# Fourier mixing and gated FFN on one core: four units' products ahead of the shift patch, and eight shift2 units beside the first up products

**Profiler page.** The page is one execution under the profiler, slowest core; times in us unless marked ns, Lnnn a source line. Parts: engine busy times, 40 slices in busy tenths (PEclk is TensorE's granted clock), DMA queues, the critical chain, the costliest instruction groups (busy, mean ns, idle before and its releaser), DMA issues.

```text
span 1635.7 us, 18429 instructions
## 1 busy us (share of the span) xinstructions
PE 1581.6 (97%) x7025; PEld 1230.4 (75%) x7025; DVE 1270.5 (78%) x1182; ACT 549.3 (34%) x668; POOL 17.8 (1%) x32
## 2 busy tenths in 40 slices
PE   5999989999999999999999999999999999999997
PEld 4663333788888888888888888888888888888875
DVE  6758998868888888877777777777777777777878
ACT  5320112553333333333333333333333333333332
POOL 0000000100000000000000000000000000000000
PEclk9999999999999999999999999999999999999998
DMA  8999997724444444333333333333333333332352
GB/s 336 363 411 412 410 398 280 306 78 154 155 154 155 154 155 154 129 104 103 103 103 103 103 103 103 103 103 103 103 103 102 103 102 104 102 104 102 105 204 103
DMA packets 97035, 272.71 MB, mean 167 GB/s; under 512 B 4388, under 2 KB 5716, under 8 KB 85076
## 3 DMA queue, kind: packets, MB, share of 16 engines
q1 hardware_dynamic: 93664, 249.91, 42.5%
q0 software_dynamic: 3184, 22.14, 3.8%
q10 hardware_dynamic: 144, 0.07, 0.0%
HBM read 263.71 MB, written 8.39 MB: 166 GB/s over the span
## 4 chain that ended last, share of the span: by engine, by line
PE 82%; DVE 12%; DMA 2%; issue 2%; ACT 1%; SPq 0%; DVEq 0%; ACTq 0%
PE banks L1371 16%; PE banks L1372 16%; PE banks L1373 16%; PE banks L1708 11%; PE banks L1712 11%; PE banks L1710 11%; DVE acc_s L869 2%; DVE acc_a L869 2%; DVE acc_b L1070 1%; DVE mixw L967 1%; DMA raw<-in_w_ada 1%; DMA xres<-in_x 1%; DVE stp L1210 1%; PE banks L1389 1%; DMA raw<-in_w_ffn_out 1%
## 5 line engine op out<-in xcount | busy, mean ns | idle before, releaser
L1210 DVE TENSOR_TENSOR stp<-raw,stp 128x1024 fp32r<-128x1024 f32 x330 | 402.1, 1223 | 156.2 <-ACT stp L736 153.7
L736 ACT ACTIVATE stp<-raw 128x1024 fp32r<-128x1024 f32 x330 | 343.1, 1054 | 521.6 <-PE banks L1373 231.3
L1371 PE MATMUL banks<-acts,stp 128*128 128x512 f32 x1024 | 400.4, 391 | 0.2 <-DVE acts L1147 0.2
L1372 PE MATMUL banks<-acts,stp 128*128 128x512 f32 x1024 | 398.9, 390 | 0.0
L1373 PE MATMUL banks<-acts,stp 128*128 128x512 f32 x1024 | 398.9, 390 | 0.0
L1708 PE MATMUL banks<-stp,hid 128*128 128x512 f32 x840 | 326.9, 389 | 0.3 <-DVE stp L1210 0.3
L1712 PE MATMUL banks<-stp,hid 128*128 128x512 f32 x840 | 326.8, 389 | 0.0
L1710 PE MATMUL banks<-stp,hid 128*128 128x512 f32 x840 | 326.8, 389 | 0.0
L1231 DVE TENSOR_TENSOR dacc<-dacc,banks 128x1024 f32<-128x1024 f32 x202 | 245.6, 1216 | 14.3 <-PE banks L1712 14.3
L1371 PEld LDWEIGHTS banks<-acts,stp 128*128 128x128 f32 x1024 | 192.5, 188 | 40.5 <-DVE acts L1147 0.6
L1373 PEld LDWEIGHTS banks<-acts,stp 128*128 128x128 f32 x1024 | 192.5, 188 | 40.2
(11 more groups left out here) (203 smaller groups left out, 1243.0 us busy)
## 6 DMA issues: line engine op xcount, KB each, us to landing
raw<-in_w_ffn_in SPq DMA_DIRECT2D x64, 1024.0 KB, 7.3
raw<-in_w_ffn_out SPq DMA_DIRECT2D x64, 1024.0 KB, 5.1
raw<-in_w_ada SPq DMA_DIRECT2D x52, 1024.0 KB, 8.5
spare<-in_w_ada SPq DMA_DIRECT2D x28, 1024.0 KB, 12.7
mixw<-in_w_mix SPq DMA_DIRECT2D x16, 1024.0 KB, 15.2
gate_w<-in_w_ada POOLq DMA_DIRECT2D x16, 1024.0 KB, 5.3
xres<-in_x SPq DMA_DIRECT2D x4, 1024.0 KB, 11.7
xmix_d<-xres POOLq DMA_DIRECT2D x4, 1024.0 KB, 11.5
```

Of the source, the lines that this page charges most:

```text
L736: nc.scalar.activation(stp[:, slot, 0, :, :], source.rearrange("p (a n) -> p a n", a=2), ACT.Copy).then_inc(w_hi, 1)
L1210: nc.vector.tensor_tensor(stp[:, slot, 1, :, :], source.rearrange("p (a n) -> p a n", a=2), stp[:, slot, 0, :, :].bitcast(F32), ALU.subtra ...
L1371: nc.tensor.matmul(bank, w_hi_ap, m_hi, start=first, stop=False)
L1372: nc.tensor.matmul(bank, w_hi_ap, m_lo, start=False, stop=False)
```

**Old kernel.**

- median of 3 runs: 1641.08 us (1639.21 to 1641.23)
- profiled execution: 1637.52 us, span 1635.7 us
- PE busy over the span: 97%
- DVE busy over the span: 78%
- PE, 128x512 even products (L1503): 128 of them, mean 654 ns
- PE, 128x512 odd products (L1513): 128 of them, mean 599 ns
- 150 to 200 us: PE 47.40 us busy, DVE 49.00 us, DMA share 1.03, 410 GB/s
- 300 to 350 us: PE 50.00 us busy, DVE 32.05 us, DMA share 0.50, 186 GB/s

**Reference program.**

```python
mod_x = (silu(c) @ w_ada[0] + b_ada[0])[:, None, :]
sh1, sc1, ga1, sh2, sc2, ga2 = jnp.split(mod_x, 6, axis=-1)
hx = _rmsnorm(x, g_norm_mix[0]) * (1 + sc1) + sh1
# fourier_mix: four groups of 512 columns, FFT over tokens and over the columns of a group
f = jnp.fft.fftn(hx.reshape(b, n, 4, d // 4), axes=(1, 3), norm='ortho').real
x = x + ga1 * (f.reshape(b, n, d) @ fno_w_out[0])
h2 = _rmsnorm(x, g_norm_ffn[0]) * (1 + sc2) + sh2
x = x + ga2 * (jnp.square(jax.nn.relu(h2 @ w_ffn_in[0])) @ w_ffn_out[0])
return _rmsnorm(x, g_final)
```

**Modification.**

- The even products no longer wait for the patch. Column 0 of `fe` stays unpatched; the missing part goes into the small rows (`w_rows`, 16 copies for each of the two tokens of a tile), and `row_end` adds them with four products, not two.
- TensorE therefore runs the full products of units 0 to 3 between the steps of the shift, and their row products behind it. The row sums of d = 0 get bank 7, and `row_end(0)` moves into unit 4.
- `mix_sums` runs two units ahead of the runs of matrix-vector products (`SUMS_LEAD`). Mix units 4 and 5 are loaded into two of the spare slots, and the loads of the first two mix units move ahead of the last four shift units.
- The product that summed the shift by group over 16 k-tiles of 32 columns becomes two reductions on VectorE and four products of 2 columns.
- Eight `shift2` units, not ten, run ahead of the mix's end, so eight, not six, run beside the first up products. The five late scale units are loaded ahead of the first two up units.

```diff
+    SUMS_LEAD = 2
...
-    early_shift2 = 10
+    early_shift2 = 8
...
-    between = [3, 2, 3, 3, 3, 2] + [2] * 6 + [3] * 3 + [LATE]
+    between = [1, 3, 3, 3, 3, 3] + [3, 2, 2, 3, 3, 2, 2, 2] + [0, LATE]
...
-    runs, mix_after = [], []
-    for i, w in enumerate(mix_units):
+    runs, mix_after = [], [len(units) - 2 * SHIFT_LAST, len(units) - SHIFT_LAST]
+    for i in range(len(mix_units)):
...
-        mix_after.append(len(units) - SHIFT_LAST * (i == 0))
-        units += [("up", 0), ("up", 1)] * (i == len(mix_units) - 1) + runs[-1]
+        if i + SUMS_LEAD < len(mix_units):
+            mix_after.append(len(units))
+        units += runs[-1]
+    units += [("up", 0), ("up", 1)]
...
-    COMBINE0 = 5
-    UPDATED = [7, 9, 13]
-    AHEAD = UPDATED[-1] + 1
+    COMBINED = [4, 8, 12]
+    UPDATED = [6, 9, 13]
+    SPARE_MIX = (MIX_SLOTS, MIX_SLOTS + 1)
...
             mix_sums(0)
-            shift_vector()
+            mix_sums(1)
...
-            for n in range(MU):
-                if 1 <= n < AHEAD:
-                    mix_sums(n)
+            for n in range(MU - 1):
                 if n == 0:
-                    run_gemvs(0, 0, 2)
+                    run_gemvs(0)
+                    shift_vector()
+                if n + SUMS_LEAD < MU:
+                    mix_sums(n + SUMS_LEAD)
+                if n == 1:
+                    run_gemvs(1, 0, 2)
                     shift_token()
-                    run_gemvs(0, 2)
-                elif n < AHEAD:
+                    run_gemvs(1, 2)
+                elif n >= 2:
                     run_gemvs(n)
...
-                for k in range(DT):
-                    mm = nc.tensor.matmul(banks[0:FIRSTS, 4, 0:32], pick[:, GROUPS - 1 - k // GT:GROUPS - 1 - k // GT + FIRSTS], shift32[:, k, :],
-                                          start=(k == 0), stop=(k == DT - 1))
+                pe.wait_ge(shift_ready, 4)
+                for g in range(GROUPS):
+                    mm = nc.tensor.matmul(banks[0:FIRSTS, 4, 0:2], pick[:, GROUPS - 1 - g:GROUPS - 1 - g + FIRSTS],
+                                          group_sums[:, :, g], start=(g == 0), stop=(g == GROUPS - 1))
...
-                    mm = nc.tensor.matmul(banks[0:1, 4 * (d % 2) + 2, HALF * half:HALF * (half + 1)],
-                                          pair_of[:, half:half + 1], row_parts[:, :], start=False, stop=True,
-                                          skip_group_check=True)
-                return mm
+                    for odd in range(2):
+                        c = 2 * half + odd
+                        mm = nc.tensor.matmul(banks[0:1, 4 * (d % 2) + 2 * odd, HALF * half:HALF * (half + 1)],
+                                              pair_of[:, c:c + 1], row_parts[:, :], start=False, stop=True,
+                                              skip_group_check=True)
+                return mm.then_inc(pair_sum if d == DB - 1 else block_done, 1)
...
+            gemv_rows(SHIFT1, shift_tiles[0])
+            pe.wait_ge(f_done, 2 * F_TILES)
+            pe.wait_ge(f_zero, 1)
+            pe.wait_ge(w_lo, 1)
+            products(0)
+            gemv_rows(SHIFT1, shift_tiles[1])
+            pe.wait_ge(gemv_step, SCALE1_STEPS + SHIFT1_STEPS)
+            add_share(5, acc_a).then_inc(shift_added, 1)
+            pe.wait_ge(w_lo, 2)
+            products(1, (0,))
+            turn_rows(1, 7)
+            products(1, (1,))
+            transform_shift()
+            pe.wait_ge(w_lo, 3)
+            products(2)
+            turn_rows(2, 7, FT)
+            pe.wait_ge(w_lo, 4)
+            products(3)
+            pe.wait_ge(token_step, 10)
+            pe.wait_ge(w0_in, 48)
+            first_part(0)
+            for n in range(GROUPS):
+                row_part(n).then_inc(w_used, 1)
```

More of the change, by code:

```diff
@@ L124, in fourier_ffn_block, with mix_slot, mix_loads @@
     position = {w: u for u, w in enumerate(units)}
+    def mix_slot(n):
+        return n if n in SPARE_MIX else n % MIX_SLOTS
+    def mix_loads(n):
+        return 16 * sum(mix_slot(m) == mix_slot(n) for m in range(n + 1))
     def tables_before(w):
@@ L132, in step_at, with row_bank @@
         return p * PS + (U0 + i)
+    def row_bank(d):
+        return 4 * ((d + 1) % 2) if d else 7
     def used_before(i):
@@ L146, in taken_up @@
     def taken_up(u):
+        if not isinstance(u, int):
+            return first_after[u[1]]
         return len(units) + u if units[u][0] == "up" else u
-    holder = list(range(RAW)) + [None] * SPARE
+    first_after = {n: position[runs[n - SUMS_LEAD][-1]] for n in SPARE_MIX}
+    holder = list(range(RAW)) + [("mix", n) for n in SPARE_MIX] + [None] * (SPARE - len(SPARE_MIX))
     slot_at_unit, before_unit = list(range(RAW)), [None] * RAW
@@ L229, in fourier_ffn_block @@
         row_parts = place("row_parts", [P, HALF], F32, at_hid, skip=2 * COLS)
-        w_two = place("w_two", [P, F_TILES, 32], F32, at_hid, skip=2 * COLS + HALF)
+        w_rows = place("w_rows", [P, F_TILES, 32], F32, at_hid, skip=2 * COLS + HALF)
         w_first = place("w_first", [FIRSTS, P], F32, at_hid, skip=3 * COLS)
@@ L234, in fourier_ffn_block @@
         mixw = [place(f"mixw{i}", [P, UK, COLS], F32, at, skip=skip) for i, (at, skip) in
-                enumerate(((at_w, 2 * UNIT), (at_w, 3 * UNIT), (at_hid, UNIT), (at_hid, 2 * UNIT)))]
+                enumerate(((at_w, 2 * UNIT), (at_w, 3 * UNIT), (at_hid, UNIT), (at_hid, 2 * UNIT),
+                           (at_acts, DT * N), (at_acts, DT * N + UNIT)))]
         stp = place("stp", [P, SLOTS, 2, 2, COLS], F32R, at_w)
@@ L282, in fourier_ffn_block @@
         pick_r = place("pick_r", [P, PICK], F32R, region(PICK))
-        pair_of = small("pair_of", [P, 2])
+        pair_of = small("pair_of", [P, 4])
+        token_gap = small("token_gap", [P, F_TILES])
+        group_sums = small("group_sums", [P, 2, GROUPS])
         ssq_part = small("ssq_part", [P, TT, DB])
@@ L332, in fourier_ffn_block @@
         f_zero, pick_set = sem("f_zero"), sem("pick_set")
+        block_done = sem("block_done")
         pairs_set, row_sum, row_out, gate_sum = sem("pairs_set"), sem("row_sum"), sem("row_out"), sem("gate_sum")
         w0_in = sem("w0_in")
-        mix_full = [sem(f"mix_full{s}") for s in range(MIX_SLOTS)]
+        mix_full = [sem(f"mix_full{s}") for s in range(MIX_SLOTS + len(SPARE_MIX))]
         w_sum = sem("w_sum")
@@ L407, in consumed, with consumed_holder @@
                 return w_lo, MU + 2 * (w[1] + 1)
+            def consumed_holder(h):
+                return consumed(units[h]) if isinstance(h, int) else (w_used, h[1] + 1)
             def load(w, slot, chunk=0):
@@ L429, in load_mix @@
                     sp.wait_ge(chan_sum, F_TILES)
-                else:
-                    sp.wait_ge(w_used, n - MIX_SLOTS + 1)
-                sp.dma_start(mixw[n % MIX_SLOTS][:, :, :],
+                elif n in SPARE_MIX:
+                    sp.wait_ge(modp_lo, DT)
+                    sp.wait_ge(nyquist_ready, 1)
+                else:
+                    before = max(m for m in range(n) if mix_slot(m) == mix_slot(n))
+                    sp.wait_ge(w_used, before + 1)
+                sp.dma_start(mixw[mix_slot(n)][:, :, :],
                              mix_v[:, UK * q:UK * (q + 1), COLS * d:COLS * (d + 1)])\
-                    .then_inc(mix_full[n % MIX_SLOTS], 16)
+                    .then_inc(mix_full[mix_slot(n)], 16)
             for u, w in enumerate(units):
@@ L444, in _ @@
                 elif u >= RAW:
-                    sp.wait_ge(*consumed(units[before_unit[u]]))
+                    sp.wait_ge(*consumed_holder(before_unit[u]))
                 load(w, slot_at_unit[u])
@@ L454, in period @@
                     elif first:
-                        sp.wait_ge(*consumed(units[holder[ffn_slots[j]]]))
+                        sp.wait_ge(*consumed_holder(holder[ffn_slots[j]]))
                     else:
@@ L618, in even_copy @@
             def even_copy(d):
-                act.wait_ge(w_used, (DT // UK) * (d + 1))
+                act.wait_ge(block_done, d + 1)
                 if d >= 1:
@@ L626, in row_copy @@
             def row_copy(d):
-                act.wait_ge(row_sum, d + 1)
-                nc.scalar.activation(row_parts[:, :], banks[:, 4 * ((d + 1) % 2), 0:HALF], ACT.Copy).then_inc(row_out, 1)
+                if d == 0:
+                    act.wait_ge(w_used, GROUPS)
+                else:
+                    act.wait_ge(row_sum, d)
+                nc.scalar.activation(row_parts[:, :], banks[:, row_bank(d), 0:HALF], ACT.Copy).then_inc(row_out, 1)
             row_copy(0)
@@ L813, in _ @@
             dve.wait_ge(turned, 1)
-            nc.vector.tensor_tensor(pair_of[:, :], ident[:, 0:64:32], ident[:, 64:P:32], ALU.add).then_inc(pairs_set, 1)
+            nc.vector.tensor_tensor(pair_of[:, :], ident[:, 0:64:16], ident[:, 64:P:16], ALU.add).then_inc(pairs_set, 1)
             nc.vector.tensor_copy(c_t[:, :], banks[:, 1, 0:DT]).then_inc(vec_ready, 1)
```

(96 more changed lines are left out.)

**Estimate beforehand.** VectorE was taken to set the pace from patch to last update: 7.3 + 2.4 - 5.3 + 5.2 = 9.6 us sooner, less about 1 us given back, net 8.6 us. Forecast 1632.6 us, between 1628.5 and 1637.5.

**Effect.** About level: a run takes 0.45% more time than it did.

The changed kernel takes 1646.55 us (median of 6 runs, 1645.49 to 1647.13) against 1638.84 us (6 runs, the three of the table above among them) for the kernel before: a ratio of 1.0045, 95% interval 1.0033 to 1.0057. It is 7.7 us slower. The two profiled executions, spans of 1635.7 and 1645.1 us, lie 9.4 us apart.

What follows compares the result with a forecast made beforehand.

Steps and rivals of the forecast that it cites:

- VectorE set the pace from the patch to the last update of x: Mix, 131.46 to 270.55 us: VectorE busy nearly without a gap; TensorE and the loads keep up.
- The work that leaves this stretch: VectorE, patch to last update: three tiles' sums 7.3 us, one matrix-vector product 2.35 us, two shift2 units 5.2 us less.
- the lateness of the patch: TensorE ahead of the turned rows: about one more unit, plus one weight load before the last shift unit; 5.3 us later.
- What two shift2 units cost beside the up products: First up products: two more shift2 units, 3.1 us each, end at 320.6 us, needed about 319.6; costs about 1 us.
- The way to a slower time that the prediction named: Patch over 10 us later, last two shift2 loads waiting for slots, TensorE stalling in first chunk: about 1645 us; slower 0.04.
- a cap on the gain: Loads, full until about 268 us, save only some 5 us in front; gain then near 4 us; given less weight.

**Why the prediction was wrong.**

Main cause of the outcome: two waits of VectorE, which sets the pace of the mix. First, the patch of the first tokens (VectorE's correction for the shift, made from rows that TensorE transforms and turns) now stands behind the full products of three mix units on TensorE. It came 16.0 us later than before in the profiled executions, 12.0 us of it by the new order. Second, the first update of x was moved from mix unit 7 to unit 6, where VectorE idles 4.88 us for the gate, a vector that TensorE sums. With unit 2's products put behind the turned rows alone, the kernel took 1641.1 instead of 1646.55 us; with the update back at unit 7 alone, 1640.66 us; with both, 1635.93 us, 0.9981 of the kernel before (0.9966 to 0.9995).

- The forecast had VectorE set the pace from the patch to the last update of x. That was right. In the changed kernel it works without a gap from 147.47 to 277.00 us but for the wait for the gate.
- The work that leaves this stretch was right too: three weight tiles' sums 7.3 us, one matrix-vector product 2.4 us, two shift2 units (parts of another matrix-vector product) 5.2 us, 14.9 us together. With 4.9 us of waiting for the gate set against it, 10.0 us; the traces show 9.6 us (139.1 us from patch to update before, 129.5 after).
- The step that failed is the lateness of the patch, forecast as 5.3 us from "about one more unit, eight products of some 0.6 us". Two things were wrong. The diff puts three units ahead of the turned rows where 12 of a unit's 16 records stood before, so 2.25 units more, not one. And a unit takes 6.9 us, not 4.8: each product leaves two records, and a group of four records fills 1.72 us of the chain, while the forecast took the records' mean duration and the number of products. So 21.1 us of products stand in the chain, not 5.35. With 2.1 us saved in the group sums and 1.2 us of hidden copies, this gives 12.5 us; from the start of the chain to the patch it is 12.0 us longer (31.0 against 19.1). The other 4.1 us are a weight load that comes later (see below). The Trainium skill (FP8 and Floating Point Precision, TensorE Precision Notes) says that true FP32 takes four passes through the array. The trace agrees: 0.86 us for such a product of 512 columns against 0.23 us for an fp32r product of the same shape.
- A step was missing: the forecast did not look at where the first update of x was moved. Its gate is summed by TensorE from VectorE's own last gate product, which ends at 191.5 us; the sums (4.85 us), unit 6's products (6.9 us), the last sum and a copy end at 204.8 us, and VectorE had only one tile's sums and three products to do meanwhile.
- What two shift2 units cost beside the up products was forecast as 1 us; the stretch from the last update of x to the first reading of the up products got 2.4 us longer. TensorE waited 0.61 us for them, and then its products ran at the lower of its two clock levels for some 3 us, 0.43 us apart and not 0.23. The Trainium skill (TensorE: Matmul & The Clock Gate, "Wait — 56ns, not 53.3ns?") gives 426.7 and 215.7 ns between products of 512 columns at the two levels; the trace agrees with both within some 0.02 us. Where TensorE did not wait there, in the changed kernel with both alterations and in the kernel before with eight, not ten, shift2 units ahead of the mix's end, the stretch is 1.0 us longer than before, as forecast. That last kernel gained about 1 us by the medians (0.9988, 0.9977 to 0.9999) and 3.7 us behind the patch in its profiled execution, where the forecast makes 4.2 us of this part (5.2 less 1); the executions scatter too much to say more.
- The sum, then: 9.6 - 1.0 = 8.6 us faster was forecast, from the 1641.08 us of the first three runs (six runs gave 1638.84). The patch takes back 16.0 - 5.3 = 10.7, the gate 4.9, the up products 1.4 us: 8.4 us slower, where the profiled executions lie 9.4 and the medians 7.7 us apart. With both alterations the last update of x comes 4.0 us sooner than before, not 9.6: the patch is still 8.4 us later, 3.1 more than forecast, and VectorE waits 2.3 us for loads.
- The way to a slower time that the prediction named, a patch over 10 us later and a TensorE that stalls on late loads, 1645 us, was right in its first half. TensorE's wait in the first chunk was for VectorE's own work, not for a load, and short.
- The loads were given as a cap on the gain. They are one, but by another way: they are held by the weight slots that TensorE gives back. With all products put behind the patch, the patch came at 136.3 us, and yet the kernel took 1651.85 us, since VectorE then waited 15.1 us for loads. Giving the slots back unit by unit left that at 15.3 us and the time at 1651.4 us, since the load queue then stood 15.9 us for the slot of unit 4, whose products come behind the four others. The products of the first four units take 27.5 us: ahead of the patch they delay it, behind it they hold the loads. The Trainium skill (DMA: Bandwidth & Descriptors, Anatomy of one DMA — SWDGE (gpsimd) path) says that a wait on a semaphore happens on the sequencer that issues the transfer. The trace agrees, on SyncE's load queue: it stood up to 23.5 us for one slot in the changed kernel and 26.2 us with all products behind, and what came next in it waited too.

Not settled: why the patch's chain starts 4.1 us later. One more weight load of 1 MB stands ahead of the last two shift units, an estimated 2.6 us at the 400 GB/s of this stretch; it was not taken back alone. But an execution of the kernel before with eight shift2 units ahead, where nothing ahead of the patch changes, starts this chain 4.1 us later too. So these 4.1 us are not shown to be the change's.

**What to carry to other kernels.**

Before filling a gap of one engine with work that was to come later anyway, follow the other engine's chain that ends the gap, and count instruction by instruction what the new order puts into it; price a block of products by the distance of their starts in the chain, not by a mean duration times the number of calls. A moved consumer needs the same look: an update that is put one unit earlier can come before what it consumes. And with one queue of loads in fixed order, a buffer that is given back late holds every load behind it, so work can be put off only as long as the loads stay ahead.

**What was not expected of the hardware.**

- A full float32 product of 128x128 by 512 columns shows as two records of 0.43 us each at a granted clock of 1.00; the fp32r product of the same shape as one, 0.23 us. The rows' mean of 599 to 654 ns per record is neither.
- In the first chunk TensorE has small products (16 records of one column in 1.95 us). In all five traces where it waited 0.21 to 0.61 us just ahead of them, products behind them started 0.43 us apart for some 3 us (granted clock 0.50, the lower level of 1.2 GHz). In the four without that wait, the kernel before among them, they started 0.23 us apart (1.00, 2.4 GHz). The stretch up to the first reading of the up products was 78.4 us in the five, and 77.1 us in the two of the four that also have eight shift2 units beside it. That the wait is the cause was not tried by itself.
- Two executions of one order, the kernel before and the same kernel altered only far behind the patch, had the patch at 131.46 and at 138.23 us: 4.1 us by a later weight load, 2.6 us by a granted clock of 0.51 for 5.5 us. From the patch to the first update of x both took 64.0 us, so stretches compare better than moments.
